# The second FFN's up and gate tiles by seven half-block products, with four down lots

**Profile.** How to read it: one execution, slowest core, us unless ns; L and a number is a source line. 1 busy time by engine, 2 the same in 40 slices (tenths; PEclk the granted TensorE clock), 3 DMA queues, 4 the chain that set the end, 5 groups by cost and what they waited for, 6 DMA issues and landing times.

```text
span 2409.3 us, 43404 instructions
## 1 busy us (share of the span) xinstructions
PE 2353.9 (98%) x18393; PEld 2232.7 (93%) x18393; DVE 1571.2 (65%) x2156; ACT 914.9 (38%) x1297; POOL 454.9 (19%) x566
## 2 busy tenths in 40 slices
PE   8999999999999999999999999999999999999998
PEld 7999999999899999999999999989555599999998
DVE  7956955677655444458956957832788876666654
ACT  5533534443433222235533533234444433222222
POOL 0201200123001101001201230001212113444442
PEclk9999999999989999999999999999999999999999
DMA  4333334332115535333333352322544557889974
GB/s 132 106 102 88 101 97 136 87 83 80 51 53 152 159 103 153 103 104 99 98 112 88 112 99 75 88 79 59 158 157 158 169 157 226 295 294 300 299 236 169
DMA packets 445917, 326.20 MB, mean 135 GB/s; under 512 B 15993, under 2 KB 393125, under 8 KB 445581
## 3 DMA queue, kind: packets, MB, share of 16 engines
q1 hardware_dynamic: 425624, 273.33, 38.8%
q0 software_dynamic: 13232, 42.10, 4.9%
q10 hardware_dynamic: 6896, 8.44, 1.0%
HBM read 278.95 MB, written 44.99 MB: 134 GB/s over the span
## 4 chain that ended last, share of the span: by engine, by line
PE 85%; DVE 8%; DMA 3%; ACT 2%; issue 2%; SPq 0%; POOL 0%; DVEq 0%; ACTq 0%; POOLq 0%
PE ps L2606 56%; PE ps L2699 16%; PE ps L3237 3%; DMA m_c_ring<-in_state_mlstm_C 2%; PE ps L3029 2%; DVE m_qcs L2369 1%; PE ps L2842 1%; PE ps L3163 1%; PE ps L3209 1%; PE ps L2901 1%; DMA m_w_raw<-in_ffn_w_gate 1%; DVE m_rstd L1580 1%; DVE m_acc L2369 1%; PE ps L3150 0%; DVE m_w_lo L1565 0%
## 5 line engine op out<-in xcount | busy, mean ns | idle before, releaser
L2606 PE MATMUL ps<-m_n_hi,m_w_hi 128*128 128x260 f32 x2432 | 494.5, 285 | 6.0 <-DVE m_w_lo L1565 5.3
L2606 PE MATMUL ps<-m_n_hi,m_w_lo 128*128 128x260 f32 x2432 | 491.0, 284 | 0.0
L2606 PE MATMUL ps<-m_n_lo,m_w_hi 128*128 128x260 f32 x2432 | 490.3, 283 | 0.0
L1565 DVE TENSOR_TENSOR m_w_lo<-m_w_raw,m_w_hi 128x1024 fp32r<-128x1024 f32 (+1 forms) x226 | 305.6, 1352 | 255.6 <-ACT m_w_hi L837 159.7
L2606 PEld LDWEIGHTS ps<-m_n_hi,m_w_hi 128*128 128x128 f32 x2432 | 376.3, 189 | 9.3 <-issue 5.9
L2606 PEld LDWEIGHTS ps<-m_n_hi,m_w_lo 128*128 128x128 f32 x2432 | 376.0, 189 | 0.0
L2606 PEld LDWEIGHTS ps<-m_n_lo,m_w_hi 128*128 128x128 f32 x2432 | 375.3, 189 | 0.0
L837 ACT ACTIVATE m_w_hi<-m_w_raw 128x1024 fp32r<-128x1024 f32 (+1 forms) x194 | 213.9, 1103 | 189.5 <-PE ps L2606 183.4
L2606 PE MATMUL ps<-m_fh_hi,m_w_lo 128*128 128x260 f32 x1056 | 212.7, 283 | 0.0
L2606 PE MATMUL ps<-m_fh_hi,m_w_hi 128*128 128x260 f32 x1056 | 212.6, 283 | 0.1
L2606 PE MATMUL ps<-m_fh_lo,m_w_hi 128*128 128x260 f32 x1056 | 212.2, 282 | 0.0
(11 more groups left out here) (514 smaller groups left out, 4601.0 us busy)
## 6 DMA issues: line engine op xcount, KB each, us to landing
m_w_raw<-in_ffn_w_down SPq DMA_DIRECT2D x64, 704.0 KB, 4.6
m_c_ring<-in_state_mlstm_C SPq DMA_DIRECT2D x128, 256.0 KB, 3.8
m_u_ring<-in_state_mlstm_C SPq DMA_DIRECT2D x128, 256.0 KB, 6.0
out_C_s<-m_u_ring POOLq DMA_DIRECT2D x128, 256.0 KB, 5.6
m_w_raw<-in_ffn_w_gate SPq DMA_DIRECT2D x47, 512.0 KB, 5.0
m_w_raw<-in_ffn_w_up SPq DMA_DIRECT2D x47, 512.0 KB, 4.9
m_w_raw<-in_ev_w_in SPq DMA_DIRECT2D x32, 512.0 KB, 4.1
m_w_raw<-in_ml_w_in SPq DMA_DIRECT2D x32, 512.0 KB, 4.0
```

What stands on the lines that cost most here:

```text
L1565: v.tensor_tensor(w_lo[:, j % 2, 0:kt * P], w_raw[:, j % 2, 0:kt * P], w_hi[:, j % 2, 0:kt * P].bitcast(F32), ALU.subtract).then_inc(S("w_ ...
L2606: last = mm(out[:, t, :], w[:, j % 2, c], r[:, k0 + k, t * HT:(t + 1) * HT], start=start and k == 0 and n == 0, stop=stop and k == kt - 1 ...
```

**Timings so far.**

| | before |
|---|---|
| median of 3 runs | 2403.82 us (2401.61 to 2406.86) |
| profiled execution: time, span | 2411.09 us, 2409.3 us |
| TensorE busy, matmuls | 2353.9 us (98%), 18393 |
| VectorE busy | 1571.2 us (65%) |
| ScalarE busy | 914.9 us (38%) |
| GpSimd busy | 454.9 us (19%) |
| mean granted clock of TensorE | 0.993 |
| chain that ended last, by engine | PE 85%, DVE 8%, DMA 3%, ACT 2%, issue 2% |

**Reference program.**

```python
D_MODEL = 1024
D_FF = 2816
...
def swiglu(x, wg, wu, wd):
    return (jax.nn.silu(x @ wg) * (x @ wu)) @ wd
...
    for layer in range(DEPTH):
        ng = prm['norm_g'][layer]
        x = x + 0.5 * swiglu(rmsnorm(x, ng[0]), prm['ffn_w_gate'][layer, 0], prm['ffn_w_up'][layer, 0], prm['ffn_w_down'][layer, 0])
        hn = rmsnorm(x, ng[1])
...
        x = x + y
        x = x + 0.5 * swiglu(rmsnorm(x, ng[2]), prm['ffn_w_gate'][layer, 1], prm['ffn_w_up'][layer, 1], prm['ffn_w_down'][layer, 1])
    y = rmsnorm(x, prm['final_norm_g'])
```

**Modification.** The second FFN takes the routines of the first and third (`third_tiles`, `ffn_s`): one plain tile, then 21 tiles by seven products. Its operands, sums and split weights get places of their own, which leave room for the split results of seven tiles, so the down projection runs in four lots of 5, 5, 5 and 7 tiles. The 16 state updates go through a ring of three, twelve beside down units and four beside tiles. In its down units VectorE scales and adds the tile of a unit ahead of the low part of the weight two units on, and in the last lot it makes the next FFN's operands one unit later. The token sums that it needs are made beside the output projection of the even mixer. Waits that count events are renumbered.

```diff
-STG = (0, 2)
-NPS = (3, 1)
+NPS = (3, 1, 1)
+LOTS = ((0, 11, 22), (0, 5, 10, 15, 22), (0, 11, 22))
...
+        tile_at = h_at + 28 * T * 4
+        sm_hi = place("sm_hi", [P, NT, 7, HT], F32R, at=n_at)
+        sm_lo = place("sm_lo", [P, NT, 7, HT], F32R, at=tile_at)
+        raw_m_at = tile_at + 7 * NT * HT * 4
+        raw_m = place("raw_m", [P, 4 * NT * P], at=raw_m_at)
+        ring_at = raw_m_at + 4 * NT * P * 4
+        e_upd = place("e_upd", [P, 6, DH], at=ring_at)
+        mid_lots = 7
+        fm_at = tile_at - 2 * mid_lots * T * 4
+        fm_hi = place("fm_hi", [P, mid_lots, T], F32R, at=fm_at)
+        fm_lo = place("fm_lo", [P, mid_lots, T], F32R, at=fm_at + mid_lots * T * 4)
...
+        S_HI, S_LO = (s_hi, sm_hi, s_hi), (s_lo, sm_lo, s_lo)
+        B12_HI, B12_LO = (b12_hi, bm_hi, b12_hi), (b12_lo, bm_lo, b12_lo)
+        F_HI, F_LO = (fh_hi, fm_hi, fh_hi), (fh_lo, fm_lo, fh_lo)
+        SUM, A_OF = (s_sum, sm_sum, s_sum), (a_lot, m_lot, a_lot)
+        RAW = [(w_raw[:, :, :].rearrange("p a b -> p (a b)")[:, 0:4 * NT * P], r[:, :]) for r in (raw_b, raw_m, raw_b)]
...
+        BLOCKS = [(q, c, i, f) for q in range(3) for c in range(NLOT[q]) for i, f in enumerate(range(max(LOTS[q][c], NPS[q]), LOTS[q][c + 1]))]
...
+        E_IN_DOWN, E_IN_UP = (0, 2, 4, 6), (1, 3)
+        E_DOWN = {(0, d): m for m, d in enumerate(E_IN_DOWN)}
+        E_UP = {}
+        for c in (1, 2):
+            for i in E_IN_UP:
+                E_UP[FIRST[1][c] + i] = len(E_DOWN) + len(E_UP)
+            for d in E_IN_DOWN:
+                E_DOWN[(c, d)] = len(E_DOWN) + len(E_UP)
+        ER = 3
...
+            def down_out(q, c, d):
 
                 wide = tmp[d % 2]
-                dve.wait_ge(S("w_mm"), u + 1)
-                v.tensor_tensor(two(wide[:, :]), pair(dn_pair(c, d)), by_rstd, ALU.mult).then_inc(S("x_r"), 1)
-                dve.wait_ge(S("x_r"), count + d + 1)
-                v.scalar_tensor_tensor(x[:, d, :], wide[:, :], 0.5, x[:, d, :], ALU.mult, ALU.add).then_inc(S("x_add" if c else "f_x"), 1)
+                dve.wait_ge(S("w_mm"), DN[q] + KD * c + d + 1)
+                v.tensor_tensor(two(wide[:, :]), pair(dn_pair(q, c, d)), by_rstd, ALU.mult).then_inc(S("x_r"), 1)
+                dve.wait_ge(S("x_r"), X_R[q] + KD * c + d + 1)
+                v.scalar_tensor_tensor(x[:, d, :], wide[:, :], 0.5, x[:, d, :], ALU.mult, ALU.add)\
+                    .then_inc(S("x_add" if c + 1 == NLOT[q] else "f_x"), 1)
 
             def ffn_s(q):
 
-                xs = X_STAGE[f"dn{STG[q]}"]
-                for c in range(2):
+                xs = X_STAGE[f"dn{q}"]
+                for c in range(NLOT[q]):
+                    kt = lot_tiles(q, c)
                     for b in range(FIRST[q][c], LAST[q][c] + 1):
                         n = F0[q] + BLOCKS[b][3]
                         inner = b > FIRST[q][c]
@@ -1763,87 +1804,70 @@
                             h_low(n - 2)
                         if inner:
                             lot_low(b, B_LOT)
-                        if inner and b != FIRST[1][0]:
+                        if inner:
                             weight_sums(b)
-                        if inner:
                             up_second(b - 1)
                             gate_second(b - 1)
-                        if b != FIRST[1][0]:
+                        if b not in starts:
                             lot_low(b, C_LOT)
                         if b == FIRST[0][0]:
                             plain_up(2, 4)
                         if inner:
                             gated_up(b - 1)
-                        if b < LAST[q][c] and b != FIRST[1][0]:
+                        if b < LAST[q][c] and b not in starts:
                             lot_low(b + 1, A_LOT)
-                        if b == FIRST[q][1]:
-                            dve.wait_ge(S("f_x"), KD * (STG[q] + 1))
+                        if c and not inner:
+                            dve.wait_ge(S("f_x"), F_X[q] + KD * c)
                         gate_first(b)
+                        if b in E_UP:
+                            new_state(E_UP[b])
                     h_low(n - 1)
                     up_second(b)
-                    lo(DN[q] + KD * c, 0, FB)
+                    lo(DN[q] + KD * c, 0, kt)
                     gate_second(b)
-                    lo(DN[q] + KD * c + 1, 1, FB)
+                    lo(DN[q] + KD * c + 1, 1, kt)
                     gated_up(b)
                     h_low(n)
+                    last = c + 1 == NLOT[q]
+                    if last:
+                        acc_clear(xs)
                     if c:
-                        acc_clear(xs)
-                        dve.wait_ge(S("f_x"), KD * (STG[q] + 1))
+                        dve.wait_ge(S("f_x"), F_X[q] + KD * c)
                     for d in range(KD):
                         u = DN[q] + KD * c + d
+                        if q == 1:
+                            down_out(q, c, d)
                         if d + 2 < KD:
-                            lo(u + 2, d, FB)
-                        elif c and d + 1 == KD:
+                            lo(u + 2, d, kt)
+                        elif last and d + 1 == KD:
                             lo(u + 1, 0, KD)
-                        if not c and d == 2:
-                            lot_low(FIRST[q][1], A_LOT)
-                        if not c and d == KD - 1:
-                            lot_low(FIRST[q][1], B_LOT)
-                            weight_sums(FIRST[q][1])
-                        if q and c and 4 <= d < 7:
+                        if not last and d == 2:
+                            lot_low(FIRST[q][c + 1], A_LOT)
+                        if not last and d == KD - 1:
+                            lot_low(FIRST[q][c + 1], B_LOT)
+                            weight_sums(FIRST[q][c + 1])
+                        if q == 2 and last and 4 <= d < 7:
                             gate_weights(d - 4, 0)
                             gate_weights(d - 4, 1)
-                        down_out(c, d, u, X_R[q] + KD * c, xs)
-                        if c:
+                        if q != 1:
+                            down_out(q, c, d)
+                        if q == 1 and (c, d) in E_DOWN:
+                            new_state(E_DOWN[(c, d)])
+                        if last and q == 1:
+                            if d + 1 == KD:
+                                lo(u + 2, 1, KD)
+                            for k in ([d - 1] if d else []) + ([d] if d + 1 == KD else []):
+                                n_low_s(2, k)
+                                acc_add(xs, k, k % 2)
+                                if k in (2, 4, 6):
+                                    token_low(2, k // 2 - 1)
+                                if k in (1, 3, 5):
+                                    token_sums(2, k // 2)
+                        elif last:
...
-            def ffn_plain():
-
-                xs = NORM_S[1]
-                for c in range(2):
-                    u0 = first_unit["up1"] + c * (2 * FB + KD)
-                    if c:
-                        dve.wait_ge(S("f_x"), 2 * KD)
-                    for f in range(FB):
-                        u, n = u0 + 2 * f, KF + c * FB + f
-                        lo(u + 1, 1, KD)
-                        if n == KF:
-                            lo(u + 2, 0, KD)
-                            rows_factor(NORM_OF[1])
-                        plain(n, u)
-                        new_state(u)
-                        if n > KF:
-                            lo(u + 2, 0, KD if f + 1 < FB else FB)
-                        plain_up(n, u)
-                        h_low(n)
-                    if c:
-                        acc_clear(xs)
-                    for d in range(KD):
-                        u = u0 + 2 * FB + d
-                        lo(u + 1, d + 1, FB if d + 1 < KD else KD)
-                        down_out(c, d, u, 2 * KD + KD * c, xs)
...
+            def new_state(m):
+
+                r, b, i = m // NS, m % NS, m % ER
+                dve.wait_ge(S(f"u_slot{i}"), 64 + 16 * (m // ER + 1))
+                dve.wait_ge(S("e_kv"), m + 1)
+                for h in range(NH):
+                    sc = 1.0 - 2.0 ** (-5.0 - h) if r == 0 else fs[:, h, b:b + 1]
+                    hv = slice(h * P, (h + 1) * P)
+                    last = v.scalar_tensor_tensor(e_upd[:, i, hv], e_upd[:, i, hv], sc, e_upd[:, ER + i, hv], ALU.mult, ALU.add)
+                last.then_inc(S("e_new"), 1)
...
-                n_low(X_STAGE["out_e"], d)
+                if d + 1 == KD:
+                    lo(first_unit["up1"] + 1, 1, KD)
+                n_low_s(1, d)
                 acc_add(X_STAGE["out_e"], d, d % 2)
-            ffn_plain()
-            third_tiles()
-            ffn_s(1)
+                if d in (2, 4, 6):
+                    token_low(1, d // 2 - 1)
+                if d in (1, 3, 5):
+                    token_sums(1, d // 2)
+            for q in (1, 2):
```

(92 more changed lines are left out.)

290 lines of the change are left out of this document (125 added, 165 removed).

**Forecast.** TensorE was taken to bound the kernel, busy in all 95 us of a plain second-FFN stretch. 27 us saved less 4 (start), 5 (short lots) and 4 (updates, short units) left 14 us: 2390 us predicted, range 2380 to 2400.

**After the run.** Run time stayed within half a per cent, up by 0.26%.

The changed kernel takes 2412.52 us (median of 7 runs, 2408.04 to 2413.33) against 2404.2 us (7 runs, 2401.61 to 2408.03). The ratio is 1.0026, interval 1.0016 to 1.0036: 4 to 9 us slower.

The account below looks back on a forecast made before the run.

Parts of the forecast that it names:

- 27 us of matmuls saved: Second FFN, 21 tiles: 252 fewer matmuls, 241.5 us become 214.8 us at 121.8 ns each, 27 us less.
- 13 us of new waits: Second FFN: 4 us at its start, 5 us at short lots, 4 us for updates and short units.
- 4 us for updates and short units together: Second FFN: updates fill VectorE's blocks; in 3.6 us down units VectorE runs past where low part and update coincide; 4 us.
- 5 us for three short lots: End of three short down lots: scaling and adding precede the next block's low part; about 1.7 us each, 5 us together.
- nothing for the hand-over to the third FFN: End of the second FFN: the sum 27 - 4 - 5 - 4 has no term for this place.
- Its way to a slower kernel, near 2414 us: Short down units: load, high and low part lag, 24 units wait about 1 us each; chance of slower 0.05.
- The average: Seven-product work: VectorE busy 9.3 of a block's 10.2 us; an update adds four 0.28 us operations to four blocks.
- The start: 4 us: Second FFN's start, behind the output projection with token sums: a 1.5 us low-part wait and shorter ones, about 4 us.

**Why the prediction was wrong.**

The forecast was 14 us faster, out of 27 us of matmuls saved and 13 us of new waits. The kernel became 4 to 9 us slower.

**Main cause.** The second FFN lost 252 matmuls, 30 us at 120 ns each, and got only 2.2 us shorter (381.4 to 379.2 us in the profiled executions): 28 us went to a slightly slower pace and to waits for VectorE. VectorE's busy time in the stage rose from 186 to 316 us, so at the edges of the lots, in the short down units and wherever a state update falls, its program order now sets the time. TensorE, busy in all 381.4 us before, stood idle for 20.5 of 379.3 us, and each of these waits was for VectorE. Two runs size the two largest parts. With nearly all arithmetic of the 16 state updates left out the kernel took 2402.4 us, 10 us less by the ratios (7 to 14), and the second FFN's stretch of the profiled execution was 7.7 us shorter. With the down projection in two lots of 11 tiles besides, it took 2394.09 us, another 9 us less (3 to 14), the FFN another 10.5 us shorter, and only then was it faster than the kernel before, by 13 us. That last kernel lacks the update arithmetic that the kernel before does; two lots with it were not run.

The steps of the prediction that failed are three terms of its sum: 4 us for updates and short units together, 5 us for three short lots, and nothing for the hand-over to the third FFN. Its way to a slower kernel, near 2414 us, had the right time and another mechanism: each of the 24 short units was to wait 1 us for its weight, and all of them together waited 3.1 us. The loss came instead from VectorE falling behind beside updates, at the lots' edges and at the hand-over.

**The matmul saving: right.** In the undisturbed stretch 330 seven-product matmuls took 40 us, 121.2 ns each, and 121.8 ns had been reckoned. With two lots and no update arithmetic the stage took 361.1 us against 381.4, with TensorE still idle for 5.9 us of it.

**The state updates: found, and sized too small.** The prediction put 4 us on updates and short units together. The updates alone cost 7.7 us in the second FFN, 10 us by the ratios. The average was read rightly, 9.3 us of VectorE work in a block of 10.2 and an update to fill it; what was missed is that in a program order with so little slack the 0.9 to 1.1 us of an update are largely handed on. This is VectorE behind such an update in the changed kernel, and the matmul that waits for it (start, us, line, operation; idle time before it in brackets):

```profile
830.67 0.88 DVE L1917 SCALAR_TENSOR_TENSOR m_e_upd<-m_e_upd 128x128 f32<-128x128 f32 x4
831.48 0.69 DVE L1725 TENSOR_TENSOR m_fm_lo<-m_tmp,m_fm_hi 128x520 fp32r<-128x520 f32 x1
832.09 1.21 DVE L1680 TENSOR_TENSOR m_w_lo<-m_sm_sum,m_w_hi 128x1024 fp32r<-128x1024 f32 x1
833.22 0.68 DVE L1690 TENSOR_TENSOR m_sm_sum<-m_raw_m 128x512 f32<-128x512 f32 x1
833.82 0.68 DVE L1692 TENSOR_TENSOR m_sm_sum<-m_raw_m,m_sm_sum 128x512 f32<-128x512 f32 x1
834.42 0.42 DVE L1705 TENSOR_TENSOR m_tmp<-ps,m_acc 128x260 f32<-128x260 f32 x1
...
834.89 0.39 PE L2725 MATMUL ps<-m_sm_hi,m_m_hi 128*128 128x260 f32 x1 [1.22 <-DVE m_tmp L1705]
```

No bracket of idle time stands behind any row of VectorE: it goes from one to the next, and TensorE waits 1.2 us here for the second up half (L1705). With the update arithmetic left out this wait is gone, and 4.0 us of such waits in the stage became 0.5; with VectorE's part alone left out 1.5 us stayed. The waits for the weights of the short down units fell with the updates too, from 3.1 to 0.3 us.

**The short lots: one of three edges seen.** The prediction had one wait per short lot, for the next block's low part behind the scaling and adding of the last tile, 1.7 us each, 5 us in all. It is there, with 1.2 us three times: the low part takes 1.22 us at that place, and the 1.76 us reckoned with were a mean over places where GpSimd works beside it and makes it longer. Two more were not in the sum. Ahead of each short down lot TensorE waits 0.9 us for the last tile's low part (2.8 us together), since four tiles ahead of it cover less of that chain than ten (ahead of the last lot, with six, no such wait stands); and the next low part of the new lot is late by 0.5 us. In the run with two lots of 11 tiles all waits in and ahead of the down units are gone, and the second FFN is 10.5 us shorter than with short lots, 1.7 of them at the hand-over. The new order in the down units, scaling and adding ahead of the low part, is not a large part of the loss: with it put back the kernel took 2407.61 us, ratio 1.0006 (0.9994 to 1.0018), 1 to 9 us less, but in the profiled execution the output projection and the two FFNs together were only 1.2 us shorter. The old order takes the waits at the next lots' start down and adds 2.8 us in the last lot and 1.1 at the hand-over.

**The hand-over to the third FFN: missing from the sum.** Nothing had been put there, since the hand-over existed before without a wait. It had been covered by down units of 66 matmuls, 7.9 us. With seven tiles a unit has 42, 5.0 us, and VectorE needs 5.2 to 5.6 us from the scaling of one unit's tile to that of the next (it starts at 1078.96, 1084.60, 1089.83 and 1095.47 us), which takes in up to 0.64 us of waiting for ScalarE's high part of a weight. It falls behind; the high part of the third FFN's first weight on ScalarE then stands behind VectorE's token sums and starts at 1100.80 us, and its low part on VectorE behind that. TensorE waits 4.4 us, and its granted clock is at half for the next 3.4 us, which costs half of that. Order doesn't mend it. With the third FFN's first weight made a unit earlier the kernel took 2410.74 us (ratio 1.0020): the 4.4 us for the weight were gone, and 2.0 and 1.5 us for the last operands had come. With each tile's operands made in its own unit again, not one later, it took 2410.87 us, and the wait was 5.1 us. Longer units do help: without update arithmetic the wait was 4.4 us with seven tiles and 2.7 us with eleven.

**The start: 4 us, was about 7.** The output projection, which now also makes the token sums, takes 56.7 instead of 51.7 us. TensorE waits there 2.2 us for a low part (1.4 before), right behind it has a stretch of 3.4 us at half clock that was not there before, and stands twice for 0.6 us, for which the profile shows no releaser. The FFN's own first waits come to 2.1 us, 0.5 of them ahead of its first matmul and so in the 56.7 us already.

Together, by stretches of the profiled executions: the output projection 5.0 us longer, the second FFN 2.2 us shorter (30 saved, 28 lost), the third 1.2 us longer (part of its first unit at half clock, its first wait 0.7 us shorter). That is 4.0 us of loss, at the low end of the 4 to 9 measured. Of the 28 us lost in the second FFN 7.7 are the updates and 10.5 the short lots with a part of the hand-over; some 10 us were left with two lots and no update arithmetic: the pace (about 2 us), the first waits, one lot's edge and 2.7 us of hand-over, none of which a run took out by itself.

**GpSimd beside VectorE.** VectorE's operations with two inputs in SBUF can be longer where GpSimd works. Around an update the changed kernel has, on VectorE and then on GpSimd:

```profile
817.40 2.75 DVE L1680 TENSOR_TENSOR m_m_lo<-m_w_raw,m_m_hi 128x1536 fp32r<-128x1536 f32 x1
...
820.41 1.22 DVE L1680 TENSOR_TENSOR m_w_lo<-m_sm_sum,m_w_hi 128x1024 fp32r<-128x1024 f32 x1
...
823.39 0.43 DVE L1711 TENSOR_TENSOR m_tmp<-ps,m_acc 128x260 f32<-128x260 f32 x1
823.86 1.97 DVE L1712 TENSOR_TENSOR m_tmp<-m_tmp,m_rstd 128x260 f32<-128x260 f32 x1
825.75 2.32 DVE L1680 TENSOR_TENSOR m_w_lo<-m_sm_sum,m_w_hi 128x1024 fp32r<-128x1024 f32 x1
...
828.66 1.75 DVE L1680 TENSOR_TENSOR m_m_lo<-m_raw_m,m_m_hi 128x1536 fp32r<-128x1536 f32 x1
...
816.38 2.16 POOL L713 TENSOR_TENSOR m_sm_sum<-m_sm_sum,m_w_raw 128x512 f32<-128x512 f32 x1
818.52 4.92 POOL L747 TENSOR_SCALAR m_e_upd<-m_e_upd,m_ks 128x128 f32<-128x128 f32 x4
...
824.22 1.31 POOL L712 TENSOR_TENSOR m_sm_sum<-m_raw_m 128x512 f32<-128x512 f32 x1
825.61 1.38 POOL L713 TENSOR_TENSOR m_sm_sum<-m_sm_sum,m_raw_m 128x512 f32<-128x512 f32 x1
```

What makes VectorE's operations longer here are GpSimd's weight sums (L712, L713), hardly the update (L747). The long low parts (2.75 and 2.32 us) and the long multiply (1.97 us) each lie beside a weight sum. The low part at 820.41 us lies wholly beside the update and takes 1.22 us, as long as alone; in the whole stage no VectorE operation beside an update's arithmetic alone is more than 0.2 us longer than its like. The update pays instead: its four operations took 4.92 us, against 443 ns each in the plain stage. It also holds the next weight sum up: with the update arithmetic left out the multiply took 0.64 us, while `m_m_lo` beside a weight sum still took 2.74 us, against 1.75 alone. L1711, one input in PSUM, takes 0.41 to 0.43 us beside a weight sum and alone.

The Trainium skill, "SBUF — State Buffer", section "Who interferes with whom", says that a VectorE instruction with two SBUF inputs contends with a GpSimd instruction that reads SBUF, and that one with at most one SBUF input, outside the modes that use both ports, does not. These rows agree, and they add that beside the sums it was VectorE that became slower, beside the updates GpSimd.

It is not the main cause of what the updates cost: with VectorE's share left out and GpSimd's left in, 5.7 of the 7.7 us in the second FFN were gone already. But the weight sums on GpSimd are part of the seven-product work. In the last unit of each short lot they make VectorE's adding take 1.55 to 1.80 us instead of 0.70 and the weight's low part behind it 1.9 us instead of 0.82, and TensorE waits 0.7 to 1.0 us there for that low part. No run moved them, so how much of the loss is theirs stays open; in the undisturbed 40 us, with them, TensorE was never idle.

**What to carry to other kernels.**

A saving on the busiest engine is worth only what the second engine's program order lets through: lay its operations into the period that the shorter work leaves, edge by edge (first unit, last unit, hand-over), not as a share of busy time. Shorter units lose cover at each of their edges, so count what each unit hides before cutting it. When two reorderings of the late engine move a wait without removing it, look for work to take away.

**What was not expected of the hardware.**

A VectorE multiply of 128x260 with both inputs in SBUF took 0.43 us alone and 1.97 us beside a weight sum on GpSimd, and its mean over the stage's 21 was 0.74 us. GpSimd's own update operation went from 443 ns (mean of 64, in the plain stage) to 866 ns, while a low part on VectorE beside it kept its 1.22 us. So beside the sums VectorE paid, and beside the updates GpSimd.
